# First stage reordered: conditioning chunks by rows, x tiles in pairs, and part of its work moved into the convolution stage

## The edit

The four conditioning chunks are cut as 512 rows by 1024 columns instead of 1024 by 512, so that one product accumulates over two chunks. Only five chunks are fetched at first; three more are let in at steps 2, 5 and 8 of the prefix loop, the rest after the first stage. The x tiles are loaded and normalized in pairs, in one list that puts most of the prefix ahead of the main rows; the third pair is not issued before the third conditioning chunk has landed. The tables of the prefix are recorded after the first loads. Two of the four groups of main transposes, and the operations of the main tables, are recorded between the groups of the convolution, whose first half of the weights now visits the row blocks 0 and 1 of all columns before the blocks 2 and 3.

```diff
@@ -240,7 +241,10 @@
+        def adak(v, kh):
+            return w_ada[kh * 512:(kh + 1) * 512, v * 1024:(v + 1) * 1024].rearrange("(kc p) n -> p kc n", p=128)
+
+        chunks = [adak(1, 0), adak(1, 1), adak(0, 0), adak(0, 1), wchunk(w_in, 0, 512)]
...
-        rstate = {"load": 0, "use": 0}
+        rstate = {"load": 0, "use": 0, "limit": 5}
...
         def ring_fill():
-            while rstate["load"] < len(chunks) and r_free:
+            while rstate["load"] < min(len(chunks), rstate["limit"]) and r_free:
                 i = rstate["load"]
                 sl = r_free.pop(0)
                 r_slot[i] = sl
-                dma("pool", ring_t[sl][:, :, :], chunks[i], [], [("ring", sl)], ("ring", sl))
+                dst = ring_t[sl][:, :, :]
+                if i < 4:
+                    dst = dst.rearrange("p (kc a) n -> p kc (a n)", a=2)
+                dma("pool", dst, chunks[i], [], [("ring", sl)], ("ring", sl))
                 rstate["load"] += 1
+
+        def ring_open(n):
+            rstate["limit"] = n
+            ring_fill()
...
-        def load_x(src, t):
+        def load_x(src, t, gate=()):
...
-            dma("sp", scr[xi][:, :], src[t * 128:(t + 1) * 128, :], [], SK(xi), ("xt", xi))
+            dma("sp", scr[xi][:, :], src[t * 128:(t + 1) * 128, :], list(gate), SK(xi), ("xt", xi))
...
-        build_tables(xf[0], xfk[0], xf[3], xfk[3], xf[1:3], xfk[1:3])
+        p_tab = table_ops(xf[0], xfk[0], xf[3], xfk[3], xf[1:3], xfk[1:3])
...
+        def mod_Tk(v, col, bks, tmp, tmpk):
+            for kh in range(2):
+                slot, skey = ring_use()
+                for n in range(2):
+                    for kc in range(4):
+                        mm(pa[bks[n]], ("pa", bks[n]), crep[:, kh * 4 + kc, :], [("crep", kh * 4 + kc)], slot[:, 2 * kc + n, :], [skey],
+                           kh == 0 and kc == 0, kh == 1 and kc == 3)
+                ring_rel(skey)
+            for n in range(2):
+                mod_evict(bks[n], n, col, tmp[n], tmpk[n])
+            mod_bias(v, col)
...
         def mxs(t):
             i = t % 4
-            if (t // 4) % 2 == 0:
+            if t < 4:
                 return X[:, 2 * i:2 * i + 2, 1536:2048]
-            return scr[6 + i // 2][:, (i % 2) * 512:(i % 2 + 1) * 512].bitcast(BF16).rearrange("p (a m) -> p a m", a=2)
+            if t < 8:
+                return halves(scr[6 + i // 2][:, (i % 2) * 512:(i % 2 + 1) * 512].bitcast(BF16))
+            return halves(Z[:, 4 + (t - 8) // 2, (t % 2) * 1024:(t % 2 + 1) * 1024])
 
         def mxsK(t):
             i = t % 4
-            if (t // 4) % 2 == 0:
+            if t < 4:
                 return [("X", 2 * i, 3), ("X", 2 * i + 1, 3)]
-            return [SH(6 + i // 2, i % 2)]
+            if t < 8:
+                return [SH(6 + i // 2, i % 2)]
+            return [("Z", 4 + (t - 8) // 2, 2 * (t % 2) + a) for a in range(2)]
...
+        def x_load(kind, t, gate=()):
+            x_of[kind, t] = load_x(x_pre if kind == "p" else x_main, t, gate)
+
+        def x_norm(kind, t):
+            col = t if kind == "p" else 16 + t
+            for u in (t, t + 1):
+                xi = x_of[kind, u]
+                if kind == "p":
+                    sq_stats(scr[xi][:, :], SK(xi), xs_pre(u), xs_preK(u), col + u - t)
+                else:
+                    sq_stats(halves(scr[xi][:, :]), SK(xi), mxs(u), mxsK(u), col + u - t)
+            rs_stats(col, 2)
+            for u in (t, t + 1):
+                xi = x_of[kind, u]
+                if kind == "p":
+                    scale_x(scr[xi][:, :], SK(xi), xs_pre(u), xs_preK(u), col + u - t)
+                else:
+                    scale_x(halves(scr[xi][:, :]), SK(xi), mxs(u), mxsK(u), col + u - t)
...
-        for t in range(6):
-            p_load(t)
-            if t % 2 == 1:
-                rs_stats(t - 1, 2)
-                p_scale(t - 1)
-                p_scale(t)
+        pairs = [("p", t) for t in range(0, 12, 2)] + [("m", 0), ("p", 12), ("m", 2), ("p", 14)] + [("m", t) for t in range(4, 16, 2)]
+        p_next = [0]
+        n_next = [0]
+
+        def pair_load(gate=()):
+            if p_next[0] < len(pairs):
+                kind, t = pairs[p_next[0]]
+                p_next[0] += 1
+                x_load(kind, t, gate)
+                x_load(kind, t + 1, gate)
+
+        def pair_norm():
+            kind, t = pairs[n_next[0]]
+            n_next[0] += 1
+            x_norm(kind, t)
+            pair_load()
+
+        pair_load()
+        pair_load()
+        pair_load([("ring", 2)])
         cload(predec[:, :], predec_d, "predec")
-        tmp_m = rA[1]
-        mod_S(1, 0, 0, tmp_m, rAk[1])
-        mod_T(0, 8, tmp_m, rAk[1])
+        for op_ in p_tab[0:10]:
+            op_()
+        pair_norm()
+        for op_ in p_tab[10:18]:
+            op_()
+        tmp_m = [rA[1], rB[1]]
+        tmp_mk = [rAk[1], rBk[1]]
+        mod_Tk(1, 0, [0, 1], tmp_m, tmp_mk)
+        mod_gain(0, 0)
+        pair_norm()
+        mod_Tk(0, 8, [2, 3], tmp_m, tmp_mk)
         s_wk, k_wk = ring_use()
-        for t in (6, 7):
-            p_load(t)
-        rs_stats(6, 2)
-        p_scale(6)
-        p_scale(7)
-        for t in range(4):
-            m_load(t)
-            if t % 2 == 1:
-                rs_stats(16 + t - 1, 2)
-                m_scale(t - 1)
-                m_scale(t)
         for kp in range(4):
-            p_tpart(0, kp, 2 + kp % 2, "act" if kp % 2 == 0 else "dve")
-        cload(kdec[:, :], kdec_d, "kdec")
-        cload(qdec[:, :], qdec_d, "qdec")
+            p_tpart(0, kp, 4 + kp, "act" if kp % 2 == 0 else "dve")
+        pair_norm()
         cload(flagc[:, :], flag_d, "flagc")
         cload(convw[:, :], convw_d, "convw")
-        cload(mask, mask_d, "mask")
         MA = [4, 5, 6, 7]
-        for g in range(5):
-            for i in range(4):
-                t = 4 * g + i
-                if g < 4:
-                    p_k(t)
-                if g < 3:
-                    p_tpart(g + 1, i, 2, "act")
-                if g >= 1:
-                    p_m(t - 4, range(4), MA)
-                if g < 4:
-                    m_tpart(g, i, 3, "dve" if i % 2 == 0 else "act")
-                if g < 2:
-                    p_load(t + 8)
-                if g < 3:
-                    m_load(t + 4)
-                if i % 2 == 1:
-                    if g < 2:
-                        rs_stats(t + 7, 2)
-                        p_scale(t + 7)
-                        p_scale(t + 8)
-                    if g < 3:
-                        rs_stats(16 + t + 3, 2)
-                        m_scale(t + 3)
-                        m_scale(t + 4)
-                if g == 3 and i == 3:
-                    for k in R8:
-                        S.op("dve", lambda e, k=k: e.tensor_copy(out=uTh[:, k, :], in_=uT_ap(3, k)[:, 510:512]),
-                             reads=[uT_key(3, k)], writes=["uTh"])
+        norm_at = {0, 1, 3, 4, 5, 6, 7, 8, 10, 12, 13}
+        for t in range(20):
+            g, i = t // 4, t % 4
+            if t < 16:
+                p_k(t)
+            if t >= 4:
+                p_m(t - 4, range(4), MA)
+            if g < 3 and i >= 2:
+                for kp in (2 * i - 4, 2 * i - 3):
+                    p_tpart(g + 1, kp, 2 + kp % 2, "act")
+            if g in (2, 3) and i < 2:
+                for kp in (2 * i, 2 * i + 1):
+                    m_tpart(g - 2, kp, 2 + kp % 2, "dve")
+            if t in norm_at:
+                pair_norm()
+            if t == 11:
+                S.op("dve", lambda e: e.tensor_copy(out=uTh[:, :, :].rearrange("p (a b) m -> p a b m", a=2),
+                                                    in_=Z[:, 6:8, :].rearrange("p a (b m) -> p a b m", b=4)[:, :, :, 510:512]),
+                     reads=[uT_key(3, k) for k in R8], writes=["uTh"])
+            if t in (2, 5, 8):
+                ring_open(rstate["limit"] + 1)
+            if t == 10:
+                cload(kdec[:, :], kdec_d, "kdec")
+                cload(qdec[:, :], qdec_d, "qdec")
+                cload(mask, mask_d, "mask")
         ring_rel(k_wk)
         for t in range(16):
             mm(pa[0], ("pa", 0), ones_bf[:, :], ["ones"], kd_ap[t], [kd_key[t]], t == 0, t == 15)
@@ -603,8 +646,12 @@
             for t in range(16):
                 p_m(t, [4 + k], [MB[k]])
             m_evict(4 + k, MB[k])
+            if k < 2:
+                pair_norm()
+        ring_open(len(chunks))
-        build_tables(scr[5][:, :], SK(5), scr[6][:, :], SK(6), [state, state], [ST4, ST4])
+        m_tab = table_ops(scr[5][:, :], SK(5), scr[6][:, :], SK(6), [state, state], [ST4, ST4])
+        c_groups = [0]
...
-            for jj in range(4):
-                j = jg * 4 + jj
-                for tb in range(4):
+            if jg == 0:
+                c_order = [(jj, tb) for half in range(2) for jj in range(4) for tb in (2 * half, 2 * half + 1)]
+            else:
```

(71 more changed lines are left out.)

## The program it belongs to

```python
# x (4, 4096, 1024) f32, c (4, 1024) f32
mod = einsum('bd,de->be', silu(c), w_ada) + b_ada
sh1, sc1, g1, sh2, sc2, g2 = split(mod[:, None, :], 6, axis=-1)

u = rmsnorm(h, norm1_w) * (1.0 + sc1) + sh1
proj = einsum('bsd,de->bse', u, w_in)
q, k, v, og, cb, cc, cx, ga, gb = split(proj, ...)   # 512 512 and seven of 1024

qh, kh = rotary(q, positions), rotary(k, positions) * 128 ** -0.5
ret = head_groupnorm(retention(qh, kh, v))           # carries a state along the sequence
y_ret  = einsum('bse,ed->bsd', silu(og) * ret, w_ret_out)
y_conv = einsum('bse,ed->bsd', cb * causal_conv3(cc * cx, conv_w), w_conv_out)
merged = sigmoid(ga) * y_ret + sigmoid(gb) * y_conv
h = h + g1 * einsum('bsd,de->bse', merged, w_o)

u2 = rmsnorm(h, norm2_w) * (1.0 + sc2) + sh2
h = h + g2 * einsum('bsf,fd->bsd', square(relu(einsum('bsd,df->bsf', u2, w_ff1))), w_ff2)
return rmsnorm(h, final_norm_w)
```

## The kernel as it stood

| what | value |
|---|---|
| time, median of 3 runs | 1384.87 us (1382.81 to 1385.54) |
| the profiled execution's own time | 1386.09 us |
| its span, slowest of 8 cores | 1384.3 us (cores 1373.6 to 1384.3) |
| busy, TensorE (PE) | 1231.7 us, 89% |
| busy, VectorE (DVE) | 485.0 us, 35% |
| busy, ScalarE (ACT) | 426.8 us, 31% |
| busy, GpSimd (POOL) | 498.8 us, 36% |
| mean granted TensorE clock, this core | 0.950 |
| in 20 to 40 us: PE busy, granted clock, DMA | 3.75 us, 0.58, 211 GB/s |
| in 120 to 140 us: the same | 14.19 us, 0.72, 161 GB/s |
| in 180 to 200 us: the same | 19.87 us, 1.00, 15 GB/s |
| in 200 to 220 us: the same | 10.34 us, 0.77, 0 GB/s |

### Profiler output for the unedited kernel

How to read it: one execution, slowest core, us unless ns; L and a number is a source line. 1 busy time by engine, 2 the same in 40 slices (tenths; PEclk the granted TensorE clock), 3 DMA queues, 4 the chain that set the end, 5 groups by cost and what they waited for, 6 DMA issues and landing times.

```text
span 1384.3 us, 18883 instructions; the slowest of 8 cores (1373.6 to 1384.3 us)
## 1 busy us (share of the span) xinstructions
PE 1231.7 (89%) x6167; PEld 584.3 (42%) x6288; DVE 485.0 (35%) x932; ACT 426.8 (31%) x722; POOL 498.8 (36%) x513
## 2 busy tenths in 40 slices
PE   1246897999999998997799999789999999999997
PEld 0123443444444454543344444344444444444443
DVE  6334556555511156666101333261000152000045
ACT  2245422222211146766432112144330023332011
POOL 2134500000000057778563345116662125664012
PEclk8576898999999999999799999889999999999999
DMA  9996020060244130000816864978454548954423
GB/s 181 199 219 183 22 31 1 1 92 2 28 64 62 24 54 1 2 1 13 118 31 98 149 97 81 250 225 163 73 81 73 92 134 174 148 84 70 69 69 137
DMA packets 88639, 124.33 MB, mean 90 GB/s; under 512 B 4704, under 2 KB 73312, under 8 KB 88544
## 3 DMA queue, kind: packets, MB, share of 16 engines
q0 software_dynamic: 69680, 70.26, 35.6%
q1 hardware_dynamic: 16560, 44.48, 9.7%
q10 hardware_dynamic: 2304, 8.39, 1.7%
HBM read 176.59 MB, written 16.78 MB: 140 GB/s over the span
## 4 chain that ended last, share of the span: by engine, by line
PE 80%; DMA 9%; DVE 4%; issue 2%; POOL 2%; ACT 1%; DVEq 0%; SPq 0%; POOLq 0%; ACTq 0%
PE PS L293 78%; DMA ring<-w_ada 4%; DMA scr<-x_pre 3%; DMA scr<-brow 2%; DMA h1s<-scr 1%; PE PS L418 1%; DVE scr L808 1%; PE PS L870 1%; DVE scr L492 1%; DVE scr L490 0%; POOL ring L235 0%; DVE bn L842 0%; DVE scr L327 0%; ACT scr L757 0%; POOL rstd L401 0%
## 5 line engine op out<-in xcount | busy, mean ns | idle before, releaser
L293 PE MATMUL PS<-X,ring 128*128 128x512 bf16 x2509 | 565.9, 381 | 12.5 <-ACT scr L639 9.6
L293 PEld LDWEIGHTS PS<-X,ring 128*128 128x128 bf16 x2560 | 251.1, 98 | 313.9 <-issue 18.5
L293 PE MATMUL PS<-ring,Z 128*128 128x512 bf16 x873 | 210.4, 395 | 14.1 <-DVE G_t L390 12.6
L293 PEld LDWEIGHTS PS<-ring,Z 128*128 128x128 bf16 x896 | 89.6, 101 | 121.5 <-issue 27.9
L293 PE MATMUL PS<-Y,ring 128*128 128x512 bf16 x499 | 117.7, 379 | 2.5 <-DVE scr L702 1.8
L1053 ACT ACTIVATE scr<-PS 128x512 f32<-128x512 f32 x128 | 76.3, 597 | 140.7 <-PE PS L293 94.3
L293 PE MATMUL PS<-ring,X 128*128 128x512 bf16 x493 | 115.0, 379 | 1.0
L1072 DVE TENSOR_TENSOR AR<-PS,G_t 128x512 f32<-128x512 f32 x16 | 11.1, 692 | 295.0 <-PE PS L293 295.0
L293 PE MATMUL PS<-ring,Y 128*128 128x512 bf16 x502 | 112.9, 379 | 0.5
L694 ACT ACTIVATE scr<-PS 128x512 f32<-128x512 f32 x64 | 38.2, 597 | 187.5 <-PE PS L293 183.4
L235 POOL DMA_DIRECT2D ring<-w_in x17 | 15.6, 919 | 209.6 <-PE PS L293 196.5
(11 more groups left out here) (143 smaller groups left out, 1312.9 us busy)
## 6 DMA issues: line engine op xcount, KB each, us to landing
ring<-w_ff POOLq DMA_DIRECT2D x32, 1024.0 KB, 8.9
ring<-w_in POOLq DMA_DIRECT2D x17, 1024.0 KB, 19.5
scr<-x_main SPq DMA_DIRECT2D x32, 512.0 KB, 10.5
ring<-w_ada POOLq DMA_DIRECT2D x12, 1024.0 KB, 19.7
scr<-x_pre SPq DMA_DIRECT2D x16, 512.0 KB, 15.0
h1s<-scr SPq DMA_DIRECT2D x16, 512.0 KB, 6.6
scr<-h1s SPq DMA_DIRECT2D x32, 256.0 KB, 4.6
y<-scr ACTq DMA_DIRECT2D x16, 512.0 KB, 4.3
```

The source lines that it names most:

```text
L293: S.op("pe", lambda e: e.matmul(out, lhsT, rhs, start=start, stop=stop), reads=list(lkeys) + list(rkeys), writes=[okey])
```

## Measured

Run time went down by 1.7%.

The kernel after took 1360.78 us (median of 4 runs, 1357.73 to 1362.84), against 1384.74 us before (1382.81 to 1385.54); the ratio is 0.9827, with a 95% interval from 0.9806 to 0.9849. That is 24.0 us faster, where 52 us were forecast, and 6.8 us above the upper end of the range.

The account below looks back on a forecast made before the run. Before the convolution the kernel was taken to wait for data, not arithmetic. Convolution start 58 us earlier, less 5.6 us returned to it, gives about 52 us, 1333 us; range 1318 to 1354 us, 8 times in 10.

Parts of the forecast that it names:

- The tables were taken at 23 us: Between stage end at 192.4 us and convolution matmuls at 215.4 us: the 23 us of main tables would go.
- the piece of the chain at 215.4 us: In the old kernel's chain of waits: taken as the start of the convolution matmuls, after stage work ending at 192.4 us.
- The key products were to start at 55 us instead of 109.5 us: Start of the first stage: five chunks and six x tiles are 50 us of transfers, so key products can start near 55 us.
- The price of a transfer: DMA engines in the first 140 us: 8.1 us for each weight chunk and 1.6 us for each x tile.
- The stage was to take 95 to 105 us from there: First stage, from 55 us: 95 to 105 us, partly following DMA at a low clock, ending near 155 us.
- the 83 us of the prediction: Old first stage: the time it was said to need from 109.5 us to 192.4 us.
- the last prefix tile, forecast to land near 95 us: Transfers: seven chunks and 20 tiles ahead of or with it, 89 us, so it lands near 95 us.
- What was returned to the convolution: Between convolution groups: 64 transposes, 3.6 us, and perhaps 2 us for evictions and table operations; 5.6 us lost.
- the 2 us added for evictions and table operations: Between convolution groups: perhaps 2 us of added cost besides the transposes' 3.6 us.
- The way to a slower end: Normalizations queued ahead of evictions, tile waits stalling products, late main tiles: convolution starts at 225 us, 1398 us; slower 0.04.
- 58.4 us were booked: Start of the convolution: at about 157 us instead of 215.4 us, given as 58 us earlier.
- 5.6 us were booked as a loss: In the convolution: 3.6 us for 64 transposes plus perhaps 2 us for evictions and table operations.

## Review

### Why the prediction was wrong in size and right in direction

**The main cause of the 24 us.** The largest part, about 13 us, is the main rotary tables, which no longer stand between the first stage and the convolution. Undone one inside the other, the parts give this at the end of the convolution (median over the cores): before 368.8 us; with the new order of transfers and normalizations alone 357.4 us; with the main tables spread over the convolution groups as well 350.0 us (four cores only); with half of the main transposes there too, which is the whole change, 343.9 us. Of the first 11.4 us only 6.3 us are an earlier end of the stage; 5.5 us lie behind it and are, by the rows, the tables again, whose sixteen small multiplications (5.68 us) became one (1.23 us). (These are differences of medians; they add up only nearly.) So the tables gave about 5.5 + 7.4 = 13 us, the transposes 6 us, and the new order 6 us. Spreading the tables alone over the convolution of the old kernel confirms the largest part: 13.0 us at this mark, and 1375.95 us against 1386.5 us. In the old kernel TensorE stood 9.6 us for the tables and then ran at a granted clock of 0.50 for some 6 us, which cost about 2.8 us more. The change is faster mainly because work of VectorE, and transposes, left the front of the convolution, and less because data comes in a better order. Inside the 6 us of the new order the single parts were not all told apart: going back towards the old alternation of tiles costs about 3 us, taking the hold on the chunks out of the new kernel nothing that can be told from the noise (0.5 us), though on the old kernel the hold alone brought the end of the stage 6.7 us forward; the chunks by rows, the later prefix tables, the broadcast multiplication and the order of the row blocks were not run by themselves.

**The tables were taken at 23 us; wrong.** The prediction read the piece of the chain at 215.4 us as the start of the convolution. The chain shows the last thing that held up the end, not the first thing that an engine did: TensorE had started the convolution at 193.8 us and run 12.0 us ahead, so only 9.6 us were idle. In the sum, the 215.4 - 193.8 = 21.6 us were booked as time to be won though 12.0 us of work had been done in them. That spreading the tables over the convolution still gave 13 us, more than the 9.6 us, is the lower clock behind the stand, which the prediction did not have.

**The key products were to start at 55 us instead of 109.5 us; right for the new kernel, wrong for the old.** The median is 59.3 us after, 4 us late; TensorE waits 12.8 us there for the first weight chunk of w_in. But the old loop's first key product ran at 68.4 us, and on the slowest core its fifth at 96.4 us; 109.5 us, again a piece of the chain, was a stop in the middle of the loop. The head start is 9 us, not 54 us. The price of a transfer, from which the 55 us came, held: 8.3 us a chunk and 1.6 us a tile, against 8.1 and 1.6 us.

**The stage was to take 95 to 105 us from there; it took 171.4 - 59.3 = 112 us.** Counted from the first key product in both kernels, the old stage took 187.7 - 68.4 = 119 us and not the 83 us of the prediction. I expected the transfers to set its pace. They did not: the last prefix tile, forecast to land near 95 us, was in the hands of ScalarE at 99 to 110 us, while on the slowest core the last rotation came at 148 us. What set the pace was a round of waits inside a step: the rotation on VectorE hands adds and a product to GpSimd, the root of the pair's variance stands behind these on GpSimd, the scaling on VectorE behind the root, the next rotation behind the scaling. On the slowest core eleven steps with a normalization took 7.1 us each, the four without one 1.7 us; late tiles have a part in this, but a small one: three of these steps, in which a tile was waited for, took 21.8 us together, against 19.2 us on a core where VectorE stood for the root in them instead. With two of the normalizations recorded ahead of the loop, those two steps fell from 12.8 us to 4.5 us and the kernel took 1352.2 us; with the transfers in the same order, and as idle from 60 to 69 us as before, but the scaling one step behind the next rotation, VectorE's waits for the root fell from 28 us to 3 us, the stage ended 8.9 us sooner and the kernel took 1351.6 us. The Trainium skill, "Perfetto Trace Analysis", section "Tensor Engine Instruction (MATMUL, LD_WEIGHTS)", says that ACT, DVE and GpSimd take their instructions strictly in order. The traces agree: VectorE stands 3.7 us before a scaling, until 67.96 us, while the next rotation's product has been finished by 66.2 us at the latest.

**The idle transfers were a symptom, up to a point.** From 60 to 69 us after the change the DMA engines carried nothing: no buffer came free before the scaling at 68 us. The Trainium skill, "DMA: Bandwidth & Descriptors", section "Anatomy of one DMA — SWDGE (gpsimd) path", says, of transfers that GpSimd issues, that a wait on a semaphore is spent on the issuing sequencer and not in the DMA engines. The trace agrees for these loads, which SyncE issues: the next two are issued at 68.89 us, and the DMA share is 0.00 up to 69 us. Filled with weight chunks that were due later, the hole gave nothing (1362.8 us). With the round of waits cut, a late main tile binds: TensorE waits for it up to 12.8 us on one core and 2.7 us on another, where in the kernel after late tiles cost the slowest core about 2.6 us.

**What was returned to the convolution was priced well.** The eight groups with transposes lengthen the first half by 88.05 - 84.48 = 3.6 us, as forecast; of the 2 us added for evictions and table operations nothing is to be seen. That taking the transposes away frees more than they cost (6.1 us net) was not in the sum.

**The way to a slower end** that the prediction named, normalizations in the in-order queues ahead of evictions and rotations, did happen, but in a stage that still became shorter. It belonged in the estimate and not only in the rival.

Put together: where the first stage ends (at the convolution's halo) 58.4 us were booked (215.4 to 157) and 16.3 us came (187.7 to 171.4); in the convolution 5.6 us were booked as a loss and 8.8 us came as a gain (96.9 to 88.1). Both large misses come from a start read off a piece of the chain: 109.5 us for the first key product (68.4 us in the trace) and 215.4 us for the convolution (193.8 us).

### What to carry to other kernels

Before a stretch of idle time is booked, look at what the busy engine itself did in it: a chain of waits names the last release, and an engine that ran ahead into its free buffers has already used part of the gap; the timeline of that one engine shows it. What is left of the stand can cost more than its length, here 9.6 us and some 2.8 us at half the clock behind it. Where a loop carries a side task over two in-order engines, follow one round of it with its durations (here 6.4 us: rotation, three operations, root, scaling) before calling the loop bound by transfers, and record the second half of the side task one step later. Work of another engine that alone keeps TensorE waiting between two matmul stages can be spread over the stage that follows; here that was the largest gain.

### What the hardware showed that was not expected

Sixteen multiplications of 128 x 64 elements took 5.68 us on VectorE, one of 128 x 1024 by a broadcast operand 1.23 us: the same number of elements in about a fifth of the time. The two differ in the operation too, so what the number of instructions alone costs was not measured.

The chunks of w_ada cut as 512 rows by 1024 columns are moved in far fewer packets, but hardly cheaper. The weight queue, 0 to 60 us, of the kernel before:

```profile
q0 software_dynamic: 5127, 5.18, 66.1%
```

and of the kernel after:

```profile
q0 software_dynamic: 3152, 5.24, 62.6%
```

That is 39.7 us for 5.18 MB and 37.6 us for 5.24 MB, 7.7 and 7.2 us for each MB, 6% less with 39% fewer packets. In both windows one further chunk, of w_in, is among these, and x tiles share the engines (36.1% and 32.2%), so the 6% cannot be put down to the cut alone.
